# Two blocks on one core: a third of the second half's low weight parts made by GpSimd instead of VectorE, and a new order of its gathers

### What is the reference?

```python
for l in range(DEPTH):                       # first block
    proj = rms_norm(h) @ w_in[l] + b_in[l]
    ...
    h = h + rms_norm((sigmoid(g_a) * y_a + sigmoid(g_b) * y_b) @ w_o[l])
...
def block(xb):                               # expert layer, 128 tokens
    q = (xb @ w_q).reshape(PEER_BLOCK, PEER_HEADS, 2, PEER_HALF)
    s = jnp.einsum('thpd,hpnd->thpn', q, sub_keys)
    s_top, i_top = lax.top_k(s, PEER_TOPK)
    ...
    g = jax.nn.softmax(best, axis=-1)
    act = jax.nn.gelu(jnp.einsum('td,thkd->thk', xb, u[expert]), approximate=False)
    return jnp.einsum('thk,thkd->td', (g * act), v[expert])
```

### What was edited?

Of the pieces of the second half (j from 308 on) those with j % 3 == 2, 103 in number, get their low part from GpSimd. Whoever waits for a low part (product_T and product_rows on TensorE, the loads on SyncE, a late gather) waits for the engine that makes it. GpSimd no longer walks through STEPS by itself: it follows the order of products and beats, makes its low parts as VectorE does two pieces ahead, and issues the gathers by a new list, ISSUES, in which a row has the place of its step less 4, a token that of its step less 9, but none lies before the step that frees its buffer or makes its index.

```diff
--- before.py
+++ after.py
@@ -104,6 +104,11 @@
     return place, before
 
 
+def low_on_pool(j):
+
+    return j >= HALVES and j % 3 == 2
+
+
 def row_slot(m):
 
     return m % NSLOT if m < LATE_ROW else (m - LATE_ROW) % (NSLOT + NRAW)
@@ -115,6 +120,29 @@
 
 
 SET, SET_BEFORE = sets_in_turn()
+
+
+def issue_order():
+
+
+    place = {(kind, n): s for s, (kind, n, _, _) in enumerate(STEPS) if kind != "route"}
+    out = []
+    for s, (kind, n, _, _) in enumerate(STEPS):
+        if kind == "row":
+            made, before, ahead = ROUTED[n // 128], ("row", row_before(n) if n >= NSLOT else -1), 4
+        elif kind == "tokens":
+            made, before, ahead = place["turn", n // 32], SET_BEFORE[kind, n] or ("none", 0), 9
+            if before[0] == "finish":
+                before = ("close", before[1])
+        else:
+            continue
+        if before[1] is None or before == ("none", 0) and SET[kind, n] > 1:
+            made = BESIDE
+        out.append((max(s - ahead, made + 1, place.get(before, -1) + 1), kind, n))
+    return sorted(out, key=lambda issue: issue[0])
+
+
+ISSUES = issue_order()
 
 
 TOGETHER = {
@@ -135,6 +163,7 @@
     "dve_conv": "u_head u_kept u_done yb_done y_done cl_done ya_done",
     "dve_heads": "rot_done sx_done sm_done vv_done vm_done zn_done zm_done o_mean o_bias rl_done yo_added",
     "dve_finish": "f_mean finished",
+    "pool_low": "lo_pool",
     "dve_merge": "ty_done yl_done y2_done y2m_done y_mean scale_kept",
     "dve_norm": "x_mean xt_done xl_done res_done",
     "dve_set": "ss_set rs_set ssp_set strip_set lb_shifted lb_set",
@@ -507,6 +536,9 @@
             buffers = SETS[SET["finish", gb]]
             return HW[:, gb % 2, :] if gb > 1 else buffers[:, 0, :], buffers[:, 1, :]
 
+        def low_made(j):
+            return sig("lo_pool" if low_on_pool(j) else "lo_done").at(j)
+
         def rows_of(half):
             return WH[:, half % NSPLIT, :], WL[:, half % NSPLIT, :]
 
@@ -525,7 +557,7 @@
 
                 j = half[0]
                 i = bank(out, *key)
-                pe.wait_ge(*sig("lo_done").at(j))
+                pe.wait_ge(*low_made(j))
                 wh, wl = (w.rearrange("p (k n) -> p k n", k=nk) for w in rows_of(j))
                 cols = slice(128 * c, 128 * c + 128)
                 for k in range(nk):
@@ -542,7 +574,8 @@
 
                 j = half[0]
                 i = bank(out, *key)
-                pe.wait_ge(*sig("lo_done").at(j + 1))
+                pe.wait_ge(*low_made(j))
+                pe.wait_ge(*low_made(j + 1))
                 s = j % NSPLIT
                 wh, wl = (w[:, s:s + 2, :].rearrange("p h (k n) -> p h k n", k=8) for w in (WH, WL))
                 for q, a in enumerate(starts):
@@ -1325,10 +1358,12 @@
 
                 while low[0] < min(upto, 2 * HALVES):
                     j = low[0]
+                    low[0] += 1
+                    if low_on_pool(j):
+                        continue
                     dve.wait_ge(*sig("hi_done").at(j))
                     e.tensor_tensor(WL[:, j % NSPLIT, :], RAW[:, j % NRAW, :], f32(WH[:, j % NSPLIT, :]),
                                     ALU.subtract).then_inc(*sig("lo_done").by(j))
-                    low[0] += 1
 
             def take(n=1):
                 half[0] += n
@@ -1982,7 +2017,7 @@
                 if before is not None:
                     pool.wait_ge(*sig("dot_done").at(before))
                 elif m >= NSLOT:
-                    pool.wait_ge(*sig("lo_done").at(2 * HALVES - 1))
+                    pool.wait_ge(*low_made(2 * HALVES - 1))
                 go(out=row_at(m), out_offset=None, in_=d["peer_u_2"],
                    in_offset=bass.IndirectOffsetOnAxis(ap=IDX[:, gb % 2, n:n + 1], axis=0)).then_inc(
                        *dma(f"u_in{row_slot(m)}").by(m))
@@ -1998,11 +2033,92 @@
                        in_offset=bass.IndirectOffsetOnAxis(ap=IDXT[:, gb % 2, t:t + 1], axis=0)).then_inc(
                            *dma(f"v_in{q}").by(v, c))
 
-            for kind, n, _, _ in STEPS:
-                if kind == "row":
-                    rows_in(n)
-                elif kind == "tokens":
-                    tokens_in(n)
+            follow, low, half, issued = Follow(beats), [0], [0], [0]
+
+            def issues(upto):
+
+                while issued[0] < len(ISSUES) and ISSUES[issued[0]][0] <= upto:
+                    _, kind, n = ISSUES[issued[0]]
+                    issued[0] += 1
+                    if kind == "row":
+                        rows_in(n)
+                    else:
+                        tokens_in(n)
+
+            def splits(upto):
+                while low[0] < min(upto, 2 * HALVES):
+                    j = low[0]
+                    low[0] += 1
+                    if low_on_pool(j):
+                        pool.wait_ge(*sig("hi_done").at(j))
+                        pool.e.tensor_tensor(WL[:, j % NSPLIT, :], RAW[:, j % NRAW, :], f32(WH[:, j % NSPLIT, :]),
+                                             ALU.subtract).then_inc(*sig("lo_pool").by(j))
+
+            def beat(n=1):
+                for _ in range(n):
+                    _, upto = follow.more()
+                    if upto:
+                        issues(upto)
+
+            def products(n, halves=1, beats_each=1):
+                for _ in range(n):
+                    half[0] += halves
+                    splits(half[0] + 2)
+                    beat(beats_each)
+
+            def heads(p, g):
+                for h in range(5):
+                    if h < 4:
+                        products(4)
+                    if h > 0:
+                        beat(2)
+                    if h < 4:
+                        products(2, 2, 3 if g == 0 else 2)
+                    if h > 0:
+                        products(4, 1, 2)
+                    if h < 4:
+                        beat(1 + g)
+                        products(4)
+                        beat(3 if p == 0 else 2)
+
+            def second():
+                side = iter(SIDE)
+
+                def beside():
+                    kind, _, _ = next(side, (None, 0, 0))
+                    if kind == "v":
+                        products(1, 2, 2)
+                    elif kind == "g":
+                        products(1)
+
+                products(12)
+                for level in range(-1, 8):
+                    for u in range(3):
+                        if level < 0:
+                            beside()
+                            beat()
+                        else:
+                            beat()
+                            if side_after(level, u):
+                                beside()
+                for _ in range(len(SIDE)):
+                    beside()
+                beat(4)
+                products(4, 2, 2)
+                products(16)
+
+            for g in range(2):
+                for l in range(DEPTH):
+                    p = DEPTH * g + l
+                    products(48)
+                    if p == 2:
+                        beat()
+                    heads(p, g)
+                    products(8)
+                    products(4, 2, 3 if p == 0 else 2)
+                second()
+            assert half[0] == 2 * HALVES
+            issues(len(STEPS))
 
 
         def sync_program(sp):
@@ -2014,7 +2130,7 @@
                 while loaded[0] < min(upto, 2 * HALVES):
                     j = loaded[0]
                     if j >= NRAW:
-                        sp.wait_ge(*sig("lo_done").at(j - NRAW))
+                        sp.wait_ge(*low_made(j - NRAW))
                     go(RAW[:, j % NRAW, :], d["halves"][j % HALVES]).then_inc(*dma(f"raw_in{j % NRAW}").by(j))
                     loaded[0] += 1
 
```

### What did one profiled run look like?

One profiled execution on the slowest core, in us unless ns is written; L12 is line 12 of the kernel. 1 busy time (PEld: TensorE's weight loads), 2 busy tenths in 40 slices (PEclk: granted clock), 3 DMA queues, 4 the chain that ended last, 5 costly groups with the idle time before them and its releaser, 6 DMA issues.

```text
span 3507.2 us, 46874 instructions
## 1 busy us (share of the span) xinstructions
PE 2607.9 (74%) x19064; PEld 2187.9 (62%) x19064; DVE 2148.5 (61%) x3916; ACT 1088.9 (31%) x1575; POOL 1151.7 (33%) x1028
## 2 busy tenths in 40 slices
PE   7999889999888867998879999878886300233354
PEld 7999789989878857877778877766574000000010
DVE  5555556555547699988878767664448698454300
ACT  4434445443442433443344334343132000000000
POOL 0000000000000001454335555433513667777675
PEclk9999999999999989999989999989998555555667
DMA  4544344544443425988789999887954979999899
GB/s 174 177 161 156 118 156 164 192 155 156 158 149 114 157 91 194 361 315 310 279 295 398 404 392 389 312 314 258 345 197 168 354 252 365 369 409 407 347 406 360
DMA packets 259062, 918.70 MB, mean 262 GB/s; under 512 B 31584, under 2 KB 33280, under 8 KB 258336
## 3 DMA queue, kind: packets, MB, share of 16 engines
q0 software_dynamic: 147456, 536.94, 40.0%
q1 hardware_dynamic: 111392, 378.77, 30.5%
HBM read 899.73 MB, written 15.86 MB: 261 GB/s over the span
## 4 chain that ended last, share of the span: by engine, by line
PE 44%; DVE 19%; POOL 16%; DMA 10%; issue 8%; ACT 3%; SPq 0%; DVEq 0%; ACTq 0%
PE PS L532 9%; PE PS L534 9%; PE PS L533 9%; POOL US L1997 5%; DMA US<-in_peer_v,IDXT 4%; DMA US<-in_peer_u,IDX 4%; POOL RAW L1986 4%; DVE WL L1329 3%; POOL US L1986 3%; DVE US L1365 3%; PE PS L551 3%; PE PS L586 3%; PE PS L552 3%; PE PS L553 3%; PE PS L688 3%
## 5 line engine op out<-in xcount | busy, mean ns | idle before, releaser
L1986 POOL DMA_INDIRECT US<-in_peer_u,IDX x360 | 450.4, 1251 | 1897.2 <-DVE GW L1473 1315.1
L532 PE MATMUL PS<-XH,WH 128*128 128x256 f32 (+1 forms) x3136 | 907.8, 289 | 69.5 <-DVE WL L1329 44.4
L533 PE MATMUL PS<-XL,WH 128*128 128x256 f32 (+1 forms) x3136 | 898.5, 287 | 0.0
L534 PE MATMUL PS<-XH,WL 128*128 128x256 f32 (+1 forms) x3136 | 898.1, 286 | 0.0
L1329 DVE TENSOR_TENSOR WL<-RAW,WH 128x1024 fp32r<-128x1024 f32 x616 | 740.7, 1218 | 132.0 <-ACT WH L918 130.6
L918 ACT ACTIVATE WH<-RAW 128x1024 fp32r<-128x1024 f32 x616 | 640.6, 1051 | 435.1 <-PE PS L553 226.7
L532 PEld LDWEIGHTS PS<-XH,WH 128*128 128x128 f32 x3136 | 602.1, 192 | 112.3 <-issue 52.8
L534 PEld LDWEIGHTS PS<-XH,WL 128*128 128x128 f32 x3136 | 603.0, 192 | 0.0
L533 PEld LDWEIGHTS PS<-XL,WH 128*128 128x128 f32 x3136 | 600.9, 192 | 0.0
L1997 POOL DMA_INDIRECT US<-in_peer_v,IDXT x368 | 387.9, 1054 | 230.0 <-issue 103.3
L586 PE MATMUL PS<-US,BED 128*32 128x512 f32 x1472 | 237.4, 775 | 232.6 <-DMA US<-in_peer_v,IDXT 232.5
(11 more groups left out here) (286 smaller groups left out, 4206.7 us busy)
## 6 DMA issues: line engine op xcount, KB each, us to landing
RAW<-in_halves SPq DMA_DIRECT2D x616, 512.0 KB, 4.3
US<-in_peer_v,IDXT POOLq DMA_INDIRECT x368
US<-in_peer_u,IDX POOLq DMA_INDIRECT x360, 7.2
rows<-HW SPq DMA_DIRECT2D x10, 512.0 KB, 2.7
HW<-in_x SPq DMA_DIRECT2D x8, 512.0 KB, 6.1
DT<-in_decay SPq DMA_DIRECT2D x16, 256.0 KB, 5.5
BV<-in_b_in SPq DMA_DIRECT2D x16, 256.0 KB, 6.4
values_seen<-VV SPq DMA_DIRECT2D x8, 512.0 KB, 2.7
```

Of the source, the lines that this page charges most:

```text
L532: mm(PS[:, i, 0:hi - lo], wh[:, k, cols], xh[:, k, lo:hi], start=k == 0, stop=False)
L533: mm(PS[:, i, 0:hi - lo], wh[:, k, cols], xl[:, k, lo:hi], start=False, stop=False)
L534: t = mm(PS[:, i, 0:hi - lo], wl[:, k, cols], xh[:, k, lo:hi], start=False, stop=k == nk - 1)
L1986: go(out=row_at(m), out_offset=None, in_=d["peer_u_2"], in_offset=bass.IndirectOffsetOnAxis(ap=IDX[:, gb % 2, n:n + 1], axis=0)).then_inc( ...
```

### What were the times without the change?

| | |
|---|---|
| median of 3 runs | 3512.19 us (3502.58 to 3512.73) |
| time of the profiled execution | 3508.51 us |
| its span in the trace | 3507.2 us |
| busy: TensorE, VectorE, ScalarE, GpSimd | 2607.9, 2148.5, 1088.9, 1151.7 us |

### What did the forecast say?

From about 1470 to 2680 us three chains of products on TensorE, VectorE and GpSimd were taken to share the time, then a full DMA. 25 + 15 - 15 = 25 us less gave 3487 us, range 3440 to 3535.

### Did it help?

New time over old: 1.0165, so slower.

The changed kernel takes 3571.27 us (3558.41 to 3578.24, 4 runs) against 3510.57 us before: a ratio of 1.0165 (95% interval 1.0143 to 1.0186), slower by about 60 us. The time forecast was 3487 us, so the sign was wrong, and the result lies above the range.

What follows compares the result with a forecast made beforehand.

Steps and rivals of the forecast that it cites:

- of the 37.9 + 24.7 us I take 25 us back: 1470 to 2680 us: 103 subtractions off VectorE shorten TensorE's waits for low parts (37.9) and norm's scale (24.7) by 25 us.
- strongest way to the other side: Each of 103 GpSimd subtractions holds a two-input VectorE operation back by 1218 ns; about 3530 us, three chances in ten.
- The 15 us for tokens that are issued earlier: 1470 to 2680 us: tokens issued nine steps ahead take 15 us off TensorE's 42.5 us of waits for rows of v.
- The 15 us charged for late low parts: GpSimd is in order, so low parts behind gathers (1251 ns each) or a buffer wait come late: 15 us lost.
- The 0 us for the stretch behind the products: After 2700 us the DMA is full (share 1.03) and only the order of gathers changes: 0 us.

Runs made afterwards that it cites:

- run 832: Not a run's label: three other kernels were run, and 832 to 837 us is the time of their stretch behind the products.

### Why was the prediction wrong?

- **Main cause.** GpSimd's subtractions read two tiles in SBUF, and one of them and a VectorE operation that also reads two tiles there run only one after the other. In 54 of the 95 overlaps with a low part or a dot product it was VectorE that waited, and it ended 1.08 to 1.09 us after the subtraction. The overlapped operations of all kinds cost VectorE 165 us, more than the 125 us that it was relieved of, and its busy time rose by 46 us. That this costs time by itself is shown by 40 subtractions whose results nobody reads: they made the kernel 50.6 us slower (3497.21 to 3547.83 us), and GpSimd's fills with zeros, which read nothing, cost nothing at the same places (3494.72 us).
- **The step that failed** is "of the 37.9 + 24.7 us I take 25 us back": 25 us less of TensorE's waits for low parts and for the norm's scale. It counted VectorE as relieved by 125 us; the relief was more than used up. The wait for the scale fell by 6 us (24.7 to 19.0), but those for low parts, from either engine, rose from 73.5 to 108.4 us between 1270 us and the last product. With the 103 subtractions put back on VectorE, and the rest of the change kept, the kernel takes 3497.21 us, so the 103 together cost 74 us instead of giving 25. The conflict did stand in the prediction, as its strongest way to the other side, with three chances in ten and about 3530 us. It was held too unlikely, and its price was too small: one VectorE operation (1218 ns) for each subtraction is 125 us in all, and it was 165, or 1.6 us each. An operation that is met can lose the whole 2.4 us that a subtraction lasts, and the operations that lost time are also short ones, of 0.4 to 0.7 us, which then took over 2 us.
- **The 15 us for tokens that are issued earlier** held, by the mechanism that was named. TensorE's waits for rows of v up to the last product fell from 42.5 to 28.7 us, and the new order alone, with VectorE making all low parts, lowered them to 30.0 us and made the kernel faster by 0.4% (ratio 0.9959, interval 0.9941 to 0.9978), about 15 us.
- **The 15 us charged for late low parts** was too small as a wait (47.0 us for GpSimd's low parts from 1270 us to the last product), but these waits are not what the loss hangs on: with GpSimd one piece further ahead they fell to 21.6 us, waits for VectorE's low parts grew by 22, and the time stayed at 3568.16 us (3571.27 without).
- **The 0 us for the stretch behind the products** was off by 16 us in the profiled execution (822.4 us against 838.3), in favour of the change. This was not settled: with the new order of gathers alone the stretch was 836.4 us, and in the three other kernels that were run 832 to 837 us. The reading that the DMA is full after the products rests on one window of 100 us (share 1.03); between 2800 and 2900 us of the kernel before the share was 0.74 and VectorE was busy for 92 of 100 us.
- How much of VectorE's relief was of use can only be estimated. The 40 idle subtractions cost 50.6 / 40 = 1.27 us each, the 103 real ones 74 / 103 = 0.72, which leaves about 0.55 us of gain for each low part taken off VectorE, if one of the 40 is as dear as one of the 103. The 40 idle ones stood in the stretch where VectorE is busiest, so this is an upper estimate.

### What carries over to other kernels?

Before element-wise work moves from VectorE to GpSimd, look at what VectorE runs meanwhile. Here it was two-input work on SBUF tiles, a GpSimd subtraction and such an operation ran only one after the other, and at twice VectorE's time for the same subtraction (2.4 to 2.5 us against 1.22) the exchange lost. Read the success of an unloading off the busy time of the engine that was unloaded, not off the number of its instructions. If a change has two parts, time each alone: here the new order of gathers was a gain of 15 us that the other part hid.

### What did the runs show of the hardware?

- GpSimd's subtraction of 128 x 1024 float32 takes 2.35 us at least, 2.41 in the median and up to 4.48. The Trainium skill, GPSIMD Engine Reference, "3.1 Elementwise — side-by-side cycle accounting", has 4497 ns for an addition of 2048 elements. Half of that, an estimate for 1024 elements, is 2.25 us; the 2.35 us agree roughly. The longest ones are those that waited for VectorE.
- A GpSimd fill of the same size takes 0.95 to 0.97 us and lengthens no VectorE operation, though it writes to the same memory: 31 low parts that overlapped a fill had a mean of 1.22 us.
- A few VectorE operations with one tile as input were held up as well: a TENSOR_SCALAR (BI<-BP) took 2.01 us beside a subtraction, against 0.22 us in the kernel before.
- VectorE's two-input operations with one input in PSUM (YB<-PS,YB, 414 ns) kept their time: the two that overlapped an idle subtraction had a mean of 420 ns.
